# Early loads in another order, and three groups of projection columns computed from scaled x with the shift added behind the convolution

### Which function is being tuned?

```python
def adaln(cond, w_ada, b_ada):
    return jax.nn.silu(cond) @ w_ada + b_ada  # 6 * D_MODEL values
def trunk_layer(x, mod, rope, s_ret0, s_ssd0, p):
    sh1, sc1, g1, sh2, sc2, g2 = jnp.split(mod, 6, axis=-1)
    h = x * (1 + sc1) + sh1
    proj = h @ p['w_in']                      # (L, 3592)
    q, k, v, g, z, xbc, dt_raw = jnp.split(proj, IN_SPLITS, axis=-1)
    ...                                       # retention from q, k, v, g
    # depthwise_conv: 5 taps, centred, zeros beyond both ends of a sequence
    xbc = jax.nn.silu(depthwise_conv(xbc, p['conv_w'], p['conv_b']))
    xs, bm, cm = jnp.split(xbc, (512, 768), axis=-1)
    ...                                       # SSD scan from xs, bm, cm, z, dt_raw
    mix = jnp.concatenate([o_ret, o_ssd], axis=-1) @ p['w_out']
    x = layer_norm(ALPHA * x + g1 * mix, p['ln1_g'], p['ln1_b'])
    h2 = x * (1 + sc2) + sh2
    ffn = (jax.nn.silu(h2 @ p['w_gate']) * (h2 @ p['w_up'])) @ p['w_down']
    return layer_norm(ALPHA * x + g2 * ffn, p['ln2_g'], p['ln2_b'])
```

### What does the change do?

- The order of early loads: the two scale slots of `w_ada` first, then `wBC`; x chunks 1 and 2 once `wBC` has landed; then the two shift slots and `wxs`, once chunk 1 has landed. Small constants, the cosine and sine tables and the tables of positions come later.
- All three chunks of x are kept transposed in f32 (`xTf`) and also written, multiplied by 1 + scale1 alone, to a new bf16 buffer `h0T`. The B, C and x columns are projected from `h0T`.
- The missing part of these columns, shift1 @ w_in, is one number per channel and modulation. `shift_bias` computes it by matmuls of four columns (the shift in two bf16 parts). It enters as a bias in the SiLU behind the convolution, times the sum of the five taps, and the row buffer's padding holds its negative in place of zero.
- `hT`, with the shift, is still made for all other columns; dt takes its weights from a copy.
- The row buffers are four in place of three, at another place in memory, where later the cosine and sine tables stand.
- The scheduler plans four times; from the second time on, each DMA's duration is that of a model in which two queues share the DMA engines.

```diff
+    def flows(self):
+
+        dmas = sorted((o for o in self.ops if o.is_dma), key=lambda o: o.start)
+        left = {o.idx: float(max(o.nbytes, 1)) for o in dmas}
+        queues = {True: [], False: []}
+        for o in dmas:
+            queues[o.eng == POOL].append(o)
+        begin = {o.idx: o.start + (1.9 if o.eng == POOL else 1.2) for o in dmas}
+        alone = {True: 285e3, False: 345e3}
+        shared = {True: 112e3, False: 215e3}
+        took = {}
+        t = 0.0
+        while queues[True] or queues[False]:
+            heads = {}
+            nxt = None
+            for q in (True, False):
+                if queues[q]:
+                    o = queues[q][0]
+                    if begin[o.idx] <= t + 1e-9:
+                        heads[q] = o
+                    elif nxt is None or begin[o.idx] < nxt:
+                        nxt = begin[o.idx]
+            if not heads:
+                t = nxt
+                continue
+            rate = shared if len(heads) == 2 else alone
+            step = min(left[o.idx] / rate[q] for q, o in heads.items())
+            if nxt is not None:
+                step = min(step, nxt - t)
+            t += step
+            for q, o in heads.items():
+                left[o.idx] -= step * rate[q]
+                if left[o.idx] < 1.0:
+                    queues[q].pop(0)
+                    took[o.idx] = t + 1.5 - o.start
+        return took
+
     def schedule(self):
+        took = None
+        for _ in range(4):
+            order = self.plan(took)
+            took = self.flows()
+        return order
+
+    def plan(self, took):
         ops = self.ops
         for o in ops:
             o.succ = []
+            if o.is_dma and took is not None:
+                o.cost = took[o.idx]
...
-                s0 = max(tcur[e] + 0.6, pipe[0])
-                pipe[0] = s0 + o.nbytes / 290e3
-                o.fin = pipe[0] + 1.4
+                if took is None:
+                    s0 = max(tcur[e] + 0.6, pipe[0])
+                    pipe[0] = s0 + o.nbytes / 290e3
+                    o.fin = pipe[0] + 1.4
+                else:
+                    o.fin = st + took[o.idx]
...
+    P.prio = 9000.0
     dma(SP, cols[:], cols_d[:, :], "c2")
     dma(SP, V(0, 384, F32), cf_d[:, 0:384], "c0")
-    dma(SP, smalls[:], bcast_row(R_SMALL, 48), "c3")
-    dma(SP, tailpos[:], cf_d[:, CF_TAIL:CF_TAIL + 2], "c7")
-    xst = [V(62 * K + i * 4 * K, 1024, F32) for i in range(12)]
+    xst = [V((62 + i * 4 if i < 8 else 38 + (i - 8) * 4) * K, 1024, F32) for i in range(12)]
     x_t = x_d.rearrange("(n p) f -> n p f", p=128)
 
     def x_load(ck, half, after=()):
         t0 = ck * 4 + half * 2
-        dst = V(62 * K + t0 * 4 * K, 2048, F32).rearrange("p (j f) -> p j f", j=2)
+        dst = V((62 + t0 * 4 if ck < 2 else 38 + (t0 - 8) * 4) * K, 2048, F32).rearrange("p (j f) -> p j f", j=2)
         return dma(SP, dst, x_d[t0 * 128:(t0 + 2) * 128, :].rearrange("(j p) f -> p j f", p=128), "x%d_%d" % (ck, half), after=after)
 
+    P.prio = 8900.0
     x_load(0, 0)
+    P.prio = 8800.0
     x_load(0, 1)
...
-    wa = [(ft0, mod_load(ft0)) for ft0 in (0, 8, 4, 12)]
-    wa_ops = [o for o in P.ops if o.is_dma and o.eng == POOL]
+    def early(n, load):
+        P.prio = 8000.0 - 100 * n
+        got = load()
+        P.prio = 0.0
+        return got, [o for o in P.ops if o.is_dma and o.eng == POOL][-1:]
+
+    wsc = [(ft0, early(n, lambda: mod_load(ft0))[0]) for n, ft0 in enumerate((8, 12))]
     dma(POOL, V(1536, 256, BF16), cb_d[:, 0:256], "c1")
-    x_load(1, 0, after=wa_ops[2:3])
-    x_load(1, 1, after=wa_ops[2:3])
-    x_load(2, 0, after=wa_ops[3:4])
-    x_load(2, 1, after=wa_ops[3:4])
-    xTf = V(142 * K, 8 * 512, F32).rearrange("p (k t) -> p k t", k=8)
-    nn = 0
-    for kt in range(8):
-        b = nb()
-        for j in range(4):
-            tr(PS(b, 128, j * 128), xst[j][:, kt * 128:(kt + 1) * 128])
-        if nn % 2 == 0:
-            act(xTf[:, kt, :], PS(b), AF.Copy)
-        else:
-            cp(xTf[:, kt, :], PS(b))
-        nn += 1
-    bset[0] = [4, 5, 6, 7]
-    for ft0, wv in wa:
-        mod_slot(wv, ft0)
-        if ft0 >= 8:
-            ts(sc1p[:, (ft0 - 8) * 2:(ft0 - 4) * 2], modT[:, ft0 * 2:(ft0 + 4) * 2], 1.0, ALU.add)
-    wBC = w_slot(w_in_d, 3072, 520)
-    bset[0] = [0, 1, 2, 3]
+    wBC, bc_op = early(2, lambda: w_slot(w_in_d, 3072, 520))
+    x_ops = []
+    for ck in (1, 2):
+        for half in range(2):
+            P.prio = 7000.0 - 100 * (ck * 2 + half)
+            x_ops.append(x_load(ck, half, after=bc_op))
+    P.prio = 0.0
+    wsh = [(0, early(3, lambda: w_slot(w_ada_d, 0, after=x_ops[1:2]))[0])]
+    dma(SP, smalls[:], bcast_row(R_SMALL, 48), "c3", after=bc_op)
+    dma(SP, tailpos[:], cf_d[:, CF_TAIL:CF_TAIL + 2], "c7", after=bc_op)
+    xTf = V(142 * K, 3 * 4096, F32).rearrange("p (c k t) -> p c k t", c=3, k=8)
+    h0T = V(118 * K, 8 * NT, BF16).rearrange("p (k t) -> p k t", k=8)
     sh1 = modT[:, 0:16].rearrange("p (k c) -> p k c", c=2)
     sc1p3 = sc1p[:].rearrange("p (k c) -> p k c", c=2)
+    nn = 0
+
+    def flip():
+        nonlocal nn
+        nn += 1
+        return nn % 2 == 1
 
     def modulate(dst, src, scale, bias):
-        nonlocal nn
-        if nn % 2 == 0:
+        if flip():
             act(dst, src, AF.Identity, bias=bias, scale=scale)
         else:
             ts(dst, src, scale, ALU.mult, s2=bias, op1=ALU.add)
-        nn += 1
+
+    def scaled(dst, src, scale, on_act):
+        if on_act:
+            act(dst, src, AF.Copy, scale=scale)
+        else:
+            ts(dst, src, scale, ALU.mult)
+
+    def x_turn(ck, kt):
+        b = nb()
+        for j in range(4):
+            tr(PS(b, 128, j * 128), xst[ck * 4 + j][:, kt * 128:(kt + 1) * 128])
+        first = flip()
+        if first:
+            act(xTf[:, ck, kt, :], PS(b), AF.Copy)
+        else:
+            cp(xTf[:, ck, kt, :], PS(b))
+        return b, first
 
     for kt in range(8):
-        modulate(hT[:, kt, 0:512], xTf[:, kt, :], sc1p3[:, kt, 0:1], sh1[:, kt, 0:1])
-
-    def hT_chunk(ck):
-        cond = 0 if ck < 2 else 1
+        x_turn(0, kt)
+    bset[0] = [4, 5, 6, 7]
+    for ft0, wv in wsc:
+        mod_slot(wv, ft0)
+        ts(sc1p[:, (ft0 - 8) * 2:(ft0 - 4) * 2], modT[:, ft0 * 2:(ft0 + 4) * 2], 1.0, ALU.add)
+        for kt in range(ft0 - 8, ft0 - 4):
+            scaled(h0T[:, kt, 0:512], xTf[:, 0, kt, :], sc1p3[:, kt, 0:1], kt % 2 == 0)
+    wsh.append((4, early(4, lambda: w_slot(w_ada_d, 512, after=x_ops[1:2]))[0]))
+    wxs, xs_op = early(5, lambda: w_slot(w_in_d, 2560, after=x_ops[1:2]))
+    for ck in (1, 2):
+        cond = ck // 2
         for kt in range(8):
-            b = nb()
-            for j in range(4):
-                tr(PS(b, 128, j * 128), xst[ck * 4 + j][:, kt * 128:(kt + 1) * 128])
-            modulate(hT[:, kt, ck * 512:(ck + 1) * 512], PS(b), sc1p3[:, kt, cond:cond + 1], sh1[:, kt, cond:cond + 1])
-
+            b, first = x_turn(ck, kt)
+            scaled(h0T[:, kt, ck * 512:(ck + 1) * 512], xTf[:, ck, kt, :], sc1p3[:, kt, cond:cond + 1], first)
+    for ft0, wv in wsh:
+        mod_slot(wv, ft0)
+    cp(shb[:, :, 0:2], sh1)
+    tt(shb[:, :, 2:4], sh1, shb[:, :, 0:2], ALU.subtract)
+    convb = cols[:, C_CONVB:C_CONVB + 8].unsqueeze(2).to_broadcast([128, 8, 2])
+    cp(cwb, cols[:, C_CONVW:C_CONVW + 40].rearrange("p (c j) -> p c j", j=5))
+    tt(wsum[:], cwb[:, :, 0], cwb[:, :, 1], ALU.add)
+    for j in range(2, 5):
+        tt(wsum[:], wsum[:], cwb[:, :, j], ALU.add)
+
+    def shift_bias(wv, ct0):
+        b = nb()
+        for j in range(4):
+            for kt in range(8):
+                mm(PS(b, 4, j * 4), wv[:, kt, j * 128:(j + 1) * 128], shb[:, kt, :], kt == 0, kt == 7)
+        c4 = slice(ct0, ct0 + 4)
+        cp(bs4[:, c4, :], PS(b, 16).rearrange("p (c n) -> p c n", n=4))
+        tt(bsh[:, c4, :], bs4[:, c4, 0:2], bs4[:, c4, 2:4], ALU.add)
+        ts(npad[:, c4, :], bsh[:, c4, :], -1.0, ALU.mult)
+        tt(cbias[:, c4, :], bsh[:, c4, :], wsum[:, c4].unsqueeze(2).to_broadcast([128, 4, 2]), ALU.mult)
+        tt(cbias[:, c4, :], cbias[:, c4, :], convb[:, c4, :], ALU.add)
+
+    shift_bias(wBC, 4)
+    cp(wdt, wBC[:, :, 512:520])
+    shift_bias(wxs, 0)
+    for ck in (0, 1, 2):
+        cond = ck // 2
+        for kt in range(8):
+            modulate(hT[:, kt, ck * 512:(ck + 1) * 512], xTf[:, ck, kt, :], sc1p3[:, kt, cond:cond + 1], sh1[:, kt, cond:cond + 1])
+    bset[0] = [0, 1, 2, 3]
 
...
+        dma(SP, tpos, cf_d[:, CF_DELTA:CF_DELTA + 384], "tpos", after=xs_op)
...
-    def fm_proj(wv, j, ck, b):
+    def fm_proj(wv, j, ck, b, src=hT):
         for kt in range(8):
-            mm(PS(b), wv[:, kt, j * 128:(j + 1) * 128], hT[:, kt, ck * 512:(ck + 1) * 512], kt == 0, kt == 7)
+            mm(PS(b), wv[:, kt, j * 128:(j + 1) * 128], src[:, kt, ck * 512:(ck + 1) * 512], kt == 0, kt == 7)
 
...
-    xbcR = [V(116 * K + i * 3100, XW, BF16) for i in range(3)]
```

(34 more changed lines are left out.)

### Where does the old version spend its time?

One profiled execution on the slowest core, in us unless ns is written; L12 is line 12 of the kernel. 1 busy time (PEld: TensorE's weight loads), 2 busy tenths in 40 slices (PEclk: granted clock), 3 DMA queues, 4 the chain that ended last, 5 costly groups with the idle time before them and its releaser, 6 DMA issues.

```text
span 803.1 us, 12880 instructions; the slowest of 8 cores (794.5 to 803.1 us)
## 1 busy us (share of the span) xinstructions
PE 703.7 (88%) x4414; PEld 371.3 (46%) x4414; DVE 388.2 (48%) x737; ACT 295.9 (37%) x566; POOL 233.4 (29%) x215
## 2 busy tenths in 40 slices
PE   0326999999999986887989599999999999999995
PEld 0324556655565553544545254444444444444442
DVE  0214322644589999949596721212112111059665
ACT  1222334638776432677666421111111111023221
POOL 2012100027655736653876672020000000000000
PEclk9858999979999999998998899999999999999998
DMA  9999400805819093971100964476333333132112
GB/s 200 236 204 164 76 1 11 110 0 103 121 26 148 1 156 94 206 176 54 53 1 27 136 114 65 52 85 90 45 48 51 53 53 53 27 106 106 79 53 79
DMA packets 62431, 69.57 MB, mean 87 GB/s; under 512 B 6144, under 2 KB 52768, under 8 KB 62240
## 3 DMA queue, kind: packets, MB, share of 16 engines
q0 software_dynamic: 47920, 40.72, 36.4%
q1 hardware_dynamic: 14448, 28.03, 10.9%
HBM read 101.05 MB, written 8.40 MB: 136 GB/s over the span
## 4 chain that ended last, share of the span: by engine, by line
PE 74%; DMA 10%; DVE 7%; issue 6%; ACT 1%; POOL 1%; DVEq 0%; ACTq 0%; POOLq 0%; SPq 0%
PE psum L450 73%; DVE arena L484 5%; DMA arena<-w_in 4%; DMA arena<-w_ada 4%; PE psum L517 2%; DVE arena L496 1%; ACT arena L464 1%; DMA arena<-sret 1%; POOL arena L484 1%; DMA oret<-arena 1%; DVE arena L491 0%; DVE psum L484 0%; ACT L464 0%; DVE arena L501 0%; DVE arena L507 0%
## 5 line engine op out<-in xcount | busy, mean ns | idle before, releaser
L450 PE MATMUL psum<-arena 128*128 128x512 bf16 (+6 forms) x4208 | 674.5, 318 | 87.3 <-DMA arena<-w_ada 47.0
L450 PEld LDWEIGHTS psum<-arena 128*128 128x128 bf16 (+2 forms) x4208 | 342.4, 101 | 413.1 <-issue 114.0
L484 POOL TENSOR_TENSOR arena<-arena 128x512 f32<-128x512 f32 (+3 forms) x132 | 178.4, 1372 | 137.9 <-ACT arena L464 61.1
L464 ACT ACTIVATE arena<-psum 128x512 bf16<-128x512 f32 (+1 forms) x200 | 114.7, 596 | 272.1 <-PE psum L450 254.7
L484 DVE TENSOR_TENSOR arena<-arena,psum 128x512 bf16<-128x512 bf16 (+2 forms) x126 | 91.8, 736 | 214.2 <-PE psum L450 201.3
L464 ACT ACTIVATE arena<-arena 128x512 bf16<-128x512 f32 (+7 forms) x220 | 108.6, 513 | 150.2 <-DVE arena L496 102.4
L484 DVE TENSOR_TENSOR arena<-psum,arena 128x512 f32<-128x512 f32 (+3 forms) x126 | 78.6, 636 | 43.7 <-PE psum L450 38.2
L496 DVE SCALAR_TENSOR_TENSOR arena<-arena 128x512 f32<-128x512 f32 (+2 forms) x84 | 63.3, 783 | 4.7 <-ACT arena L464 3.1
L464 ACT ACTIVATE arena<-psum,arena 128x512 bf16<-128x512 f32 (+1 forms) x56 | 39.3, 717 | 40.6 <-PE psum L450 32.6
L464 ACT ACT_TABLE_LOAD x30 | 38.5, 1283 | 40.6 <-PE psum L450 22.5
L501 DVE CAST arena<-psum 128x512 bf16<-128x512 f32 (+2 forms) x39 | 22.4, 580 | 56.2 <-PE psum L450 49.8
(11 more groups left out here) (17 smaller groups left out, 65.0 us busy)
## 6 DMA issues: line engine op xcount, KB each, us to landing
arena<-w_ada POOLq DMA_DIRECT2D x12, 1024.0 KB, 19.1
arena<-x SPq DMA_DIRECT2D x6, 1024.0 KB, 11.0
arena<-w_in POOLq DMA_DIRECT2D x6, 1024.0 KB, 14.9
arena<-x SPq DMA_DIRECT2D x12, 512.0 KB, 4.4
arena<-w_gate POOLq DMA_DIRECT2D x11, 512.0 KB, 5.7
arena<-w_up POOLq DMA_DIRECT2D x11, 512.0 KB, 7.1
y<-arena SPq DMA_DIRECT2D x11, 512.0 KB, 2.6
arena<-w_down POOLq DMA_DIRECT2D x5, 1024.0 KB, 9.2
```

Of the source, the lines that this page charges most:

```text
L450: return P.op(PE, lambda e: e.matmul(out, lhsT=lhsT, rhs=rhs, start=start, stop=stop), [lhsT, rhs], [out], c)
L464: return P.op(ACT, lambda e: e.activation(out=out, in_=in_, func=func, **kw), [in_] + [v_ for v_ in (bias, scale) if isap(v_)], [out] + ([ ...
L484: return P.op(veng(eng), lambda e: e.tensor_tensor(out=out, in0=in0, in1=in1, op=op), [in0, in1], [out], vcost(eng, out, [in0, in1]))
```

### What were the times without the change?

| what | value |
|---|---|
| time, median of 3 runs | 804.84 us (802.82 to 806.87) |
| the profiled execution's own time (span of its slowest core) | 803.1 us |
| spans of the eight cores | 794.5 to 803.1 us |
| TensorE busy, of the span | 703.7 us, 88% |
| VectorE, ScalarE, GpSimd busy | 388.2, 295.9, 233.4 us |
| chain of waits | TensorE 74%, DMA 10%, VectorE 7%, issue 6% |
| DMA arena<-w_in, DMA arena<-w_ada in that chain | 4%, 4% |

### Did it help?

Faster: a run takes 1.4% less time than it did.

The changed kernel took 793.25 us (median of 4 runs, 792.36 to 793.37), beside 804.0 us before; the ratio of its runs to those of before is 0.9858, with a 95% interval of 0.9835 to 0.9881, or some 11.4 us off: clear of noise, and under 2%.

The account below looks back on a forecast made before the run. The prediction took the kernel's start to be bound by loads, with large matmuls waiting until 73.08 us. 20 us moved into idle time, minus 4, is 16 us off; it predicted 789 us, range 777 to 802.

Parts of the forecast that it names:

- That every microsecond of earlier start counts: Load-bound start, first large matmuls at 73.08 us: every microsecond sooner they start counts, as long as later loads keep up.
- The sum: 20 us moved into idle time, minus 4: Start of the kernel: 20 us of TensorE work moved into idle time, minus 4, gives 16 us off.
- The first term: Until the late loads land, TensorE does 96 B/C projection matmuls, some 20 us by the pace of 73 to 110 us.
- The second term: The 4 us subtracted from the 20; shift matmuls were to take back 2 to 4 us.
- The lower clock: At the start, some gain lost to a lower clock (0.64 from 36 to 73 us before); no separate size given.
- convolutions done early: Some time gained by convolutions done early, named beside the loss to a lower clock; no size given.
- When the loads would land: Scale slots and B/C columns in by 37 to 45 us; shift slots and x columns only near 75 to 83 us.
- The extra passes of VectorE and ScalarE: They fall where these engines were busy for about 10 of 37 us, so mostly hidden.
- The way to the other side: Reordered later stages, or convolutions awaiting late shift and x columns, stall TensorE beyond the gain, near 812 us; slower: 0.11.

### Why was the prediction right, and where its sum was off?

Forecast were 789 us, 777 to 802, and faster with a chance of 0.80; measured were 793.25 us, 1.42% less than before.

**The main cause.** The start of the kernel is bound by loads, and the change lets TensorE do work during them that it did behind them. In the first 73 us TensorE was busy for 37.21 us, beside 19.55 us before (slowest cores). When the convolutions were about done, the median core was 10.0 us ahead (135.6 beside 145.6 us), and when the last stage of 402 matmuls began it was 10.7 us ahead (691.5 beside 702.2 us); the time fell by some 11.4 us.

What each half of the change brings depends on the plan. Under the new planner the freed columns decide: with them but the loads in their old order the kernel took 793.42 to 794.34 us, as fast as with both; with the new order of loads but columns that still need the shift (and a load of tables that got in the way put earlier) it took 800.53 to 802.92 us, a ratio of 0.9943. Under the old planner freed columns alone and the new order alone gave ratios of 0.9967 and 0.9951, an estimated 2.7 and 3.9 us, and both together some 7 us (796.13 to 799.95 beside 803.84 and 804.65 us). The early lead does not foretell this: when the convolutions were about done it was 6.2, 8.0 and 10.0 us for freed columns, new order and both under the new planner, and 6.4, 7.2 and 12.7 under the old one. So the runs show where the lead comes from, and that only freed columns under the new planner carry all of it to the end; why these do is not shown. The fourth row buffer and the new places in memory stand in every changed kernel and were not tried alone.

**That every microsecond of earlier start counts** was the step that carried too far. The first large matmul came at 33.04 in place of 73.08 us, 40 us sooner, for 11.4 us. With the old order of loads it came at 67.65 us, and the kernel still took 793.42 to 794.34 us. The chain of waits says why: after the change it still runs over loads up to 80.90 us, since the x columns land at 73.28 us, as late as the last needed load did before. What is gained at the start is the work done ahead of that.

**The sum: 20 us moved into idle time, minus 4.** The first term was too large. TensorE was busy for 17.7 us more by 73 us, but not with the 96 B/C matmuls of the forecast at the pace of a later stretch; the view of groups, TensorE up to 73 us, of the kernel after, where the kernel before has no such matmul yet:

```profile
L499 PE MATMUL psum<-arena 128*128 128x512 bf16 x61 | 18.5, 450 | 8.6 <-DMA arena<-w_in 6.4 <-POOL arena L550 1.9 <-DVE arena L550 0.4
```

These 61 took 18.5 us, 0.30 each, where the last stage takes 0.216: the granted clock was 0.50 when they began (33 to 36 us). And from 36 to 73 us TensorE still stood idle for 10.8 us. At 2.4 GHz the columns of 61 such matmuls are 13.0 us of work, an estimate. The second term came out nearly right, for reasons that it did not have. By 110 us the lead in such work, of all bf16 matmuls of 128 to 512 columns on the slowest cores, is 7.7 us, so 5.3 are lost. The shift matmuls took 2.0 us in all, within the 2 to 4 forecast, and half of them lie before 73 us. From 73 to 110 us TensorE was idle for 2.83 us in place of 0.08, mostly a wait of 2.40 us for the tables that the change had moved behind the x columns, and the granted clock was 0.87 in place of 0.93, an estimated 2.2 us (0.06 of 37). The lower clock was named as a loss and set against convolutions done early, without a term of its own. On the same two cores the lead is 11.8 us when the last stage begins; the sum has no term for what came behind the convolutions. So that 793.25 us lies near 789 is in part luck.

**When the loads would land** was put too late: B/C columns forecast for 37 to 45 us and used at 33.04; shift slots and x columns forecast for 75 to 83 us, the last in at 73.28. **The extra passes of VectorE and ScalarE** were hidden, as forecast: from 36 to 73 us they were busy for 18.55 and 20.50 of 37 us.

**The way to the other side**, that the new plan disturbs later stages, points to something real, with the sign turned for this kernel. Between the first store of an SSD state and the first store of a retention state (some 125 us) a changed kernel can lose its lead. The changed kernel under the old planner was 12.8 us ahead at the first store and 4.6 us at the second, and took 796.13 to 799.95 us. Under the old planner each half alone, 6.9 us ahead at the SSD store, had nothing left at the retention store. The new order of loads with columns that need the shift lost its lead under the new planner too, from 8.5 to 1.5 us, 4.92 us of it in one wait. The changed kernel under the new planner went from 12.0 to 10.0 us: TensorE was idle there for 4.0 us, and for 8.5 to 10 us in the kernels that lost more. Yet the new planner makes nothing faster by itself: the kernel before took 807.14 and 807.58 us under it, beside 803.84 and 804.65. Why that stage costs the other changed programs 6 to 9 us of their lead, and this one 2.0, stays open; no single wait was found that holds it.

### What carries over to other kernels?

Where loads bound the start, price a change of their order by the work that can be done before the last needed load lands, not by how much sooner the first large matmul starts; parts of the change that fill the same idle time need not add up (under one planner here they did not, under the other about). An affine shift in front of a linear layer can be taken out and put in behind it as a bias, which frees the layer from the loads that make the shift. Follow the lead along the program at points that both kernels have: a plan fixed ahead can lose or keep it stages later, and a small load moved to a later place can hold an engine that works in planned order, and through it TensorE.

### What did the runs show of the hardware?

The granted clock fell while TensorE, by the profile, was busy without a gap. The view by stretches of the kernel after:

```profile
146.00:150.00 4.00, 3.52 (x29) 2.23 (x27) 1.38 (x2) 3.94 (x5) 0.00 (x0) 1.00 1.03 188
150.00:154.00 4.00, 4.00 (x26) 4.00 (x25) 0.00 (x0) 3.96 (x8) 0.00 (x0) 0.63 1.00 217
154.00:158.00 4.00, 4.00 (x19) 3.45 (x19) 0.60 (x3) 0.59 (x3) 0.00 (x0) 0.50 1.19 198
158.00:162.00 4.00, 4.00 (x13) 1.48 (x12) 4.00 (x18) 0.69 (x1) 0.50 (x1) 0.59 0.02 4
162.00:166.00 4.00, 3.15 (x16) 1.33 (x14) 3.26 (x8) 1.41 (x2) 2.57 (x3) 1.00 0.01 2
```

From 154 to 158 us the clock is 0.50, the level of 1.2 GHz, with TensorE busy for 4.00 of 4.00 us. What it did there were f32 matmuls of 16 columns (the sums of the decays), 40 of them from 150 to 160 us beside 7 large ones; the large ones took 627 ns each in the mean. The kernel before shows the same from 162 to 170 us. With freed columns and the old order of loads, 48 such matmuls stand between 152 and 167 us, and the clock from 152 to 162 us was 0.83, with TensorE busy for 9.38 of 10.00 us; so these matmuls don't always come with the full fall, and its cause was not isolated.

At the start the granted clock is 0.50 from 33 to 36 us, the level of 1.2 GHz, and the weight loads show the pace; the timeline of the kernel after:

```profile
33.04 3.57 PE L499 MATMUL psum<-arena 128*128 128x512 bf16 x8 [6.39 <-DMA arena<-w_in]
33.42 0.15 PEld L499 LDWEIGHTS psum<-arena 128*128 128x128 bf16 x1 [0.18 <-issue]
33.84 0.15 PEld L499 LDWEIGHTS psum<-arena 128*128 128x128 bf16 x1 [0.28 <-issue]
34.27 0.15 PEld L499 LDWEIGHTS psum<-arena 128*128 128x128 bf16 x1 [0.28 <-issue]
```

After 6.39 us of standing, weight loads, one for each matmul of 512 columns, follow each other every 0.42 to 0.43 us, where the 402 of the last stage took 86.92 us, 0.216 each. The Trainium skill, in "TensorE: Matmul & The Clock Gate", section "Wait — 56ns, not 53.3ns?", gives 426.7 ns from start to start with the array cold and 215.7 ns with it warm; this trace agrees.

A load of 192 KB on the SyncE queue took 7.56 us to land (73.34 to 80.90 us), with two loads of 1,024 KB issued on the GpSimd queue ahead of it, at 60.99 and 67.16 us, and VectorE stood 12.67 us at it in the kernel with columns from hT. The Trainium skill, in "DMA: Bandwidth & Descriptors", section "Issuing engines are not separate DMA queues", says that transfers share the same 16 DMA engines whichever engine started them; the DMA share of 1.11 from 73 to 81 us, and this landing, agree.
